# Second layer's down projection by seven block products, with weight blocks prepared during the first layer's

### What does this kernel compute?

```python
def conv_ffn(h, w_up, conv_w, conv_b, w_down):
    u = h @ w_up
    pad = CONV_WIDTH // 2
    u = lax.conv_general_dilated(
        u, conv_w[:, None, :].astype(u.dtype), window_strides=(1,), padding=((pad, pad),),
        dimension_numbers=('NWC', 'WIO', 'NWC'), feature_group_count=2 * D_FF) + conv_b
    g, val = jnp.split(u, 2, axis=-1)
    return (jax.nn.silu(g) * val) @ w_down
...
    for i in range(DEPTH):
        ...
        x = x + conv_ffn(rmsnorm(x, ffn_norm_g[i]), ffn_w_up[i], ffn_conv_w[i], ffn_conv_b[i],
                         ffn_w_down[i])
    return rmsnorm(x, final_norm_g)
```

### Which lines change?

In layer 1 the down projection is no longer done in 11 groups. The inner width is cut into six steps, five of four tiles and one of two. In each step the weights (two halves of inner features by even and odd output tiles) and the activations (two halves of inner features by two halves of positions) are 2x2 blocks, and seven products of sums and differences of blocks, four outputs each, stand in place of eight. The seven products are summed over the steps in seven places: three new buffers, and the four quarters of the residual, which is now held as even and odd tiles. Only in the last step are the seven sums combined into the four quarters.

The weight blocks of the five full steps are prepared in layer 0: during each of its down projection's first ten groups one pair of units is loaded, summed on VectorE, split on ScalarE, GpSimd and VectorE, and stored to DRAM. Those of the short step are loaded and prepared in layer 1's step 0. The differences of activation blocks are made on GpSimd. The squares for the final norm are taken from the quarters as they come.

```diff
--- before.py
+++ after.py
+STEPS = ((0, 2), (4, 1), (6, 2), (10, 2), (14, 2), (18, 2))
+SHORT = 1
+ORDER = ("P1", "P2", "P3", "P6", "P5", "P7", "P4")
+WEIGHT_AT = {"P1": 0, "P2": 2, "P5": 4, "P4": 6, "P7": 8, "P6": 10, "P3": 12}
+UNIT = 14
+FULL_UNITS = 4 * (len(STEPS) - 1)
...
+def sum_blocks(dve, buffers, summed, count):
+
+
+    def block(buf, at):
+        return buf[:, at:at + 2, :]
+
+    for i, (to, a, b, op) in enumerate(((8, 0, 4, ALU.subtract), (4, 4, 6, ALU.add), (10, 4, 0, ALU.subtract),
+                                        (12, 2, 10, ALU.subtract))):
+        for j, buf in enumerate(buffers):
+            if i:
+                dve.wait_ge(summed, count + 2 * i + j - 1)
+            dve.tensor_tensor(block(buf, to), block(buf, a), block(buf, b), op).then_inc(summed, 1)
...
+class Prepare:
...
+    def load(self, sp, i):
+        for j in range(2):
+            need(sp, self.stored[j], 32 * i)
+            step, q = (2 * i + j) // 4, (2 * i + j) % 4
+            first = STEPS[step + (step >= SHORT)][0]
+            for r in range(2):
+                sp.dma_start(self.raw[j][:, 4 * r:4 * r + 4, :],
+                             self.source[first:first + 4, :, 2 * q + r, :].rearrange("a p m -> p a m")) \
+                  .then_inc(self.loaded[j], 16)
+
+    def store(self, sp, i):
+        for j in range(2):
+            sp.wait_ge(self.lo_done[j], i + 1)
+            for z, part in enumerate((self.high[j], self.low[j])):
+                sp.dma_start(self.dest[2 * i + j, z], flat(part).bitcast(F32)).then_inc(self.stored[j], 16)
+
+    def wait_stored(self, eng, j):
+        eng.wait_ge(self.stored[j], 32 * self.pairs)
+
+    def sums(self, dve, i):
+        for j in range(2):
+            dve.wait_ge(self.loaded[j], 32 * i + 32)
+        sum_blocks(dve, self.raw, self.summed, 8 * i)
+
+    def split_high(self, act, i):
+        for j in range(2):
+            act.wait_ge(self.summed, 8 * i + 7 + j)
+            act.activation(self.high[j][:], self.raw[j][:], ACT.Copy).then_inc(self.hi_done, 1)
+
+    def split_low(self, eng, i, j):
+        eng.wait_ge(self.hi_done, 2 * i + j + 1)
+        eng.tensor_tensor(self.low[j][:], self.raw[j][:], self.high[j][:].bitcast(F32), ALU.subtract) \
+           .then_inc(self.lo_done[j], 1)
...
+        def block_hi(act, n):
+            s, name = n // 7, BLOCK[ORDER[n % 7]]
+            act.wait_ge(tiles_loaded[s % 2], tiles_count(s))
+            if name in DIFFERENCES:
+                act.wait_ge(y_diff, 4 * s + DIFFERENCES.index(name) + 1)
+            if n < B_RING:
+                act.wait_ge(prod, product_no(PAIRS - 1, FREE[n]))
+            else:
+                act.wait_ge(acc_ready, 4 * (n - B_RING) + 4)
+            act.activation(parts_of(n)[0], quarter(s, name), ACT.Copy).then_inc(y_hi_done, 1)
+
+        def block_lo(pool, n):
+            pool.wait_ge(y_hi_done, n + 1)
+            hi, lo = parts_of(n)
+            pool.tensor_tensor(lo, quarter(n // 7, BLOCK[ORDER[n % 7]]), hi.bitcast(F32), ALU.subtract).then_inc(y_lo_done, 1)
+
+        def tiles_count(s):
+            return 16 * sum(2 * size for i, (_, size) in enumerate(STEPS[:s + 1]) if i % 2 == s % 2)
+
+        def difference(pool, s, name):
+
+
+            i = DIFFERENCES.index(name)
+            minuend, subtrahend = {T1: (T1, B11), T2: (T2, T1), T3: (T2, B11), T4: (B21, T2)}[name]
+            if name == T1:
+                pool.wait_ge(tiles_loaded[s % 2], tiles_count(s))
+            else:
+                pool.wait_ge(y_diff, 4 * s + i)
+                pool.wait_ge(y_lo_done, 7 * s + {T2: 3, T3: 1, T4: 2}[name])
+            pool.tensor_tensor(quarter(s, name), quarter(s, minuend), quarter(s, subtrahend), ALU.subtract).then_inc(y_diff, 1)
...
+        def place(name, q):
+
+
+            return {"P1": lambda: sum1[:, q, :], "P5": lambda: sum5[:, q, :], "P6": lambda: sum6[:, q, :],
+                    "P2": lambda: x_part(2 * q, 0), "P3": lambda: x_part(2 * q, 1), "P7": lambda: x_part(2 * q + 1, 1),
+                    "P4": lambda: x_part(2 * q + 1, 0)}[name]()
...
+            def load_weights(n):
+                slot, at, first = ring(n) % W_RING, P * WEIGHT_AT[ORDER[n % 7]], 4 * (n // 7 - (n // 7 > SHORT))
+                for z in range(2):
+                    sp.dma_start(weights[slot][z].rearrange("p (u e) m -> p u (e m)", e=2).bitcast(F32),
+                                 prepared[first:first + 4, z, :, at:at + 2 * P].rearrange("u p c -> p u c")) \
+                      .then_inc(weights_loaded[slot], 16)
+
+            def load_short():
+                for u in range(2):
+                    for r in range(2):
+                        for a in range(2):
+                            k, to = 4 * u + r, 4 * r + 2 * a
+                            sp.dma_start(short_raw[:, u, to:to + 2, :], down_dram[STEPS[SHORT][0] + a, :, k:k + 3:2, :]) \
+                              .then_inc(short_loaded, 16)
+
+            def load_x(odd):
+                for k in range(odd, KT, 2):
+                    sp.dma_start(x_out(k), x_dram[:, k, :]).then_inc(x_back[k], 16)
...
+            if prepared is not None:
+                sp.wait_ge(lo_done, block_no(PAIRS - 1, "A22"))
+                load_tiles(1)
+                store_y(PAIRS - 1)
+                sp.wait_ge(prod, product_no(PAIRS - 1, "P4"))
+                load_weights(3)
+                load_x(1)
+                load_short()
+                full = [n for n in range(PHASES) if n // 7 != SHORT]
+                for n in full[W_RING:]:
+                    sp.wait_ge(acc_ready, 4 * full[ring(n) - W_RING] + 4)
+                    if n in TILES_WITH:
+                        s = TILES_WITH[n]
+                        sp.wait_ge(y_lo_done, 7 * s - 7)
+                        load_tiles(s)
+                    load_weights(n)
+                return
             for k in range(KT):
                 sp.dma_start(x_out[:, k, :], x_dram[:, k, :]).then_inc(x_back[k], 16)
             store_y(PAIRS - 1)
+            prepare.load(sp, 0)
 
             def fetch(g, s):
                 sp.wait_ge(d_hi, 4 * g - 4)
@@ -1026,12 +1254,16 @@
                 load_y(g, s)
                 load_down(g, s)
 
-            with sp.Fori(1, (GROUPS - 1) // 2) as i:
-                fetch(2 * i, 0)
-                fetch(2 * i + 1, 1)
-            fetch(GROUPS - 1, 0)
-            if ahead:
-                ahead.load(sp, last_use)
+            fetch(2, 0)
+            for i in range(prepare.pairs):
+                if i + 3 < GROUPS:
+                    fetch(i + 3, (i + 3) % 2)
+                prepare.store(sp, i)
+                if i + 1 < prepare.pairs:
+                    prepare.load(sp, i + 1)
+            ahead.load(sp, last_use)
+            for j in range(2):
+                prepare.wait_stored(sp, j)
...
+                for n in range(3, PHASES):
+                    block_hi(act, n)
+                    if n == 8:
+                        act.wait_ge(y_stored, 16 * PAIRS)
+                        for u in range(2):
+                            act.wait_ge(short_summed, 7 + u)
+                            act.activation(short_hi[:, u], short_raw[:, u], ACT.Copy).then_inc(short_hi_done, 1)
...
+                prepare.split_high(act, g - 1)
...
+            for k in range(KT - 1):
+                if k in (0, 2):
+                    prepare.wait_stored(act, k // 2)
+                act.wait_ge(acc_added, ADDS * (GROUPS - 1) + 2 * k + 2)
+                unscaled_high(act, unscaled, k)
+                if k == 0:
+                    ahead.split_high(act, last_use)
+                if 0 < k < KT - 2:
+                    unscaled_square(act, unscaled, k - 1)
...
+                if not begin:
+                    prepare.split_low(pool, g - 1, 0)
...
+                    if m == 3 and not end:
+                        prepare.sums(dve, g)
+                    if m == 6 and not end:
+                        prepare.split_low(dve, g, 1)
...
+            for n in range(PHASES):
+                s, name = n // 7, ORDER[n % 7]
+                last = s == len(STEPS) - 1
+                for q in range(4):
+                    o, to = 4 * n + q, place(name, q)
+                    dve.wait_ge(acc_ready, o + 1)
+                    psum = out_bank(o)
+                    if s == 0 and name in ("P1", "P5", "P6"):
+                        dve.tensor_copy(to, psum).then_inc(acc_added, 1)
+                        continue
+                    if s == 0 and name in ("P2", "P3"):
+                        dve.wait_ge(x_back[2 * q], 16)
+                    if s == 0 and name == "P4":
+                        dve.wait_ge(x_changed, q + 1)
+                    if last and name == "P5":
+                        dve.wait_ge(combined, 5 + q)
+                    if last and name == "P7":
+                        dve.wait_ge(c21_old, 1 + q)
+                    if last and name == "P4":
+                        dve.wait_ge(c21_two, 1 + q)
```

(156 more changed lines are left out.)

133 lines of the change are left out of this document (98 added, 35 removed).

### Where does the old version spend its time?

The page is one execution under the profiler, slowest core; times in us unless marked ns, Lnnn a source line. Parts: engine busy times, 40 slices in busy tenths (PEclk is TensorE's granted clock), DMA queues, the critical chain, the costliest instruction groups (busy, mean ns, idle before and its releaser), DMA issues. The chain is left out here.

```text
span 2795.4 us, 40167 instructions
## 1 busy us (share of the span) xinstructions
PE 2716.6 (97%) x13996; PEld 2265.4 (81%) x13996; DVE 1748.1 (63%) x2463; ACT 1317.1 (47%) x2035; POOL 1391.5 (50%) x1065
## 2 busy tenths in 40 slices
PE   8999999999999999999999999999898999999998
PEld 7788888887778888888877888887786888888886
DVE  6677777772764454555577777778428554455554
ACT  5577777772444444411245555555425444443112
POOL 1355555553687777644322222221247777775444
PEclk9999999999999999999999999999899999999998
DMA  3000000004122122522020000000321222125221
GB/s 140 25 10 10 8 8 8 18 1 160 52 91 87 70 90 90 204 91 101 34 115 29 33 31 31 31 23 24 158 106 38 91 90 85 72 104 197 92 89 60
DMA packets 54391, 195.34 MB, mean 70 GB/s; under 512 B 6544, under 2 KB 9872, under 8 KB 53776
## 3 DMA queue, kind: packets, MB, share of 16 engines
q1 hardware_dynamic: 54288, 193.95, 18.6%
HBM read 148.84 MB, written 45.09 MB: 69 GB/s over the span
## 5 line engine op out<-in xcount | busy, mean ns | idle before, releaser
L1332 PE MATMUL ffn_ps<-ffn_b,weights_hi 128*128 128x512 f32 x704 | 275.3, 391 | 9.3 <-DVE ffn_conv L1267 2.9
L1334 PE MATMUL ffn_ps<-ffn_b,weights_lo 128*128 128x512 f32 x704 | 274.2, 389 | 0.0
L1333 PE MATMUL ffn_ps<-ffn_b,weights_hi 128*128 128x512 f32 x704 | 274.2, 389 | 0.0
L1208 POOL TENSOR_TENSOR ffn_y_lo<-ffn_y_raw,ffn_y_hi 128x1024 fp32r<-128x1024 f32 x44 | 107.1, 2457 | 236.0 <-ACT ffn_y_hi L1129 236.0
L799 POOL TENSOR_TENSOR up_local_lo<-up_sums,up_local_hi 128x512 fp32r<-128x512 f32 x126 | 170.2, 1353 | 105.1 <-ACT up_local_hi L794 105.1
L409 POOL TENSOR_TENSOR weights_lo<-weights_raw,weights_hi 128x1024 fp32r<-128x1024 f32 (+2 forms) x64 | 124.5, 1949 | 191.3 <-ACT weights_hi L404 191.3
L2549 ACT ACTIVATE dif_p<-dif_s,dif_neg_max 128x1024 f32<-128x1024 f32 x128 | 143.1, 1118 | 140.3 <-DVE dif_neg_max L2754 140.3
L1332 PE MATMUL ffn_ps<-ffn_b,up_local_hi 128*128 128x512 f32 x504 | 197.8, 392 | 7.3 <-POOL up_local_lo L799 6.3
L1333 PE MATMUL ffn_ps<-ffn_b,up_local_hi 128*128 128x512 f32 x504 | 197.3, 391 | 0.0
L1334 PE MATMUL ffn_ps<-ffn_b,up_local_lo 128*128 128x512 f32 x504 | 197.2, 391 | 0.0
L1129 ACT ACTIVATE ffn_y_hi<-ffn_y_raw 128x1024 fp32r<-128x1024 f32 x44 | 44.2, 1053 | 314.8 <-PE ffn_ps L1334 314.6
(11 more groups left out here) (420 smaller groups left out, 8170.7 us busy)
## 6 DMA issues: line engine op xcount, KB each, us to landing
weights_raw<-in_up SPq DMA_DIRECT2D x44, 512.0 KB, 3.3
up_raw<-in_up SPq DMA_DIRECT2D x44, 512.0 KB, 3.9
ffn_products<-ffn_conv SPq DMA_DIRECT2D x44, 512.0 KB, 2.6
ffn_y_raw<-ffn_products SPq DMA_DIRECT2D x44, 512.0 KB, 4.1
ffn_down_raw<-in_down SPq DMA_DIRECT2D x24, 512.0 KB, 6.6
weights_raw<-in_diff_qkv SPq DMA_DIRECT2D x23, 512.0 KB, 3.2
weights_raw<-in_down SPq DMA_DIRECT2D x20, 512.0 KB, 6.2
x_spill<-x_in SPq DMA_DIRECT2D x16, 512.0 KB, 3.7
```

Source lines behind the costliest of these rows:

```text
L1332: pe.matmul(out, hi, x_hi, start=start, stop=False, skip_group_check=True)
L1333: pe.matmul(out, hi, x_lo, start=False, stop=False, skip_group_check=True)
L1334: return pe.matmul(out, lo, x_hi, start=False, stop=stop, skip_group_check=True)
```

### How long did it take before?

| what | value |
|---|---|
| median of 3 runs | 2798.03 us |
| the profiled execution's own time | 2797.17 us |
| its span in the trace | 2795.4 us |
| TensorE matmuls | 2716.6 us busy, 97% of the span, 13,996 matmuls |
| VectorE | 1748.1 us, 63% |
| ScalarE | 1317.1 us, 47% |
| GpSimd | 1391.5 us, 50% |
| HBM read and written | 148.84 MB and 45.09 MB |

### What happened to the run time?

The edit cost 1.0% of the run time.

The changed kernel takes 2827.19 us (median of 4 runs, 2821.89 to 2828.49) against 2797.22 us before. The ratio is 1.0104, with a 95% interval of 1.0086 to 1.0121: 30 us slower. The profiled execution, 2821.89 us, was the fastest of the four; its span of 2820.1 us is 24.7 us longer than that of the trace before. The trace explains these 24.7 us. The other 5 us separate single executions and are not seen in it.

What follows compares the result with a forecast made beforehand. The prediction took TensorE to bound both down projections. Its terms, −29.8 + 21 + 4 + 9 + 2 = +6 us, gave 2,804 us, range 2,772 to 2,832 us.

Steps and rivals of the forecast that it cites:

- The gain: Layer 1's down projection: 132 fewer matmuls at 0.226 us each, 29.8 us saved, all on the path.
- The first layer's sum: Layer 0's down projection: 21 us of TensorE waits over ten preparation rounds plus 4 us at the next phase.
- each round in series: Layer 0's preparation: sums, splits, stores, then next loads take 24 to 25 us a round against a group's 21.7.
- TensorE's waits in the rounds: Layer 0's ten preparation rounds: VectorE's in-order waits for loads reach TensorE, 21 us in all.
- the last group: End of layer 0: ScalarE may overwrite staging buffers only after the last stores, delaying the next phase 4 us.
- the second layer's: Layer 1's down projection: about 9 us of TensorE stops in step 0 and 2 us for the final squares.
- the tail: End of layer 1: 28 small matmuls for the squares instead of 12, costing 2 us.
- The short step: Layer 1, step 0: VectorE waits for loads and makes low parts late, stopping TensorE about 9 us.
- The rate of VectorE beside GpSimd: Preparation on VectorE: eight 128x256 sums take about 3.4 us, scaled from measured rows.
- the way to the other side: Layer 0: better-overlapping stores let rounds fit 21.7 us, no loss there, about 2,779 us; chance of faster 0.37.

### Why was the prediction right in its direction and too small in its size?

**The main cause.** The kernel is 30 us slower because the preparation in layer 0 costs 24 us, and in layer 1 the stops of TensorE take back what the seven products save. With the preparation's stores made in only two of its ten rounds, the kernel took 2802.9 us instead of 2827.2, though all loads, sums and splits were still done. With the preparation in two rounds, the short step unprepared and four additions of GpSimd cut to one column it took 2782.2 us, 14.9 us less than the kernel before.

**The gain was sized right.** The prediction took 132 matmuls off the path at 0.226 us each, 29.8 us. No run shows this number alone. The run of 2782.2 us fits it: there the part from the second attention's output projection to the final mean is 18.2 us shorter than before (754.1 against 772.3), while its trace still has a 5.2 us wait for weights and one of 0.5 us for VectorE, 1.9 us of matmuls at half clock behind the first, and 3.6 us more in the final squares (from the last large matmul to the mean 7.6 us, 4.0 before). 18.2 + 5.2 + 0.5 + 1.9 + 3.6 = 29.4.

**The first layer's sum came out right, 25 us forecast and 24.0 measured, but by luck: its parts did not.** The prediction had each round in series: sums, high part, low part, stores, and only then the next loads, 24 to 25 us against a group of 21.7. The ten rounds came 22.96 to 24.53 us apart, 23.3 on average. In the ninth the compute part was 8.4 us until the first store, where 9 to 10 were assumed, and stores with the next loads 14.6, where 15 were (until the last store landed 10.9 us, forecast 8.8; the last loads 3.6). So the mechanism is as forecast, but TensorE's waits in the rounds were 10.1 us rather than 21. In their place the last group cost more than the 4 us forecast: a further wait of 3.0 us and 5.0 us more before the next phase, because ScalarE waited 6.8 us for the last stores and 5.4 us for the weights loaded behind them. With the tenth round left out the last group lost nothing, and the kernel took 2814.2 us. Behind the two longest stops, 2.4 and 3.0 us, matmuls followed each other at 0.43 us instead of 0.227, which cost 3.7 us, a term the prediction did not have. 10.1 + 3.0 + 5.0 + 3.7 make 21.8 of the 24.0 us; the other 2.2 lie at the edges of the nine stops, where matmuls do not overlap. One part was forecast twice too large, and the others made up for it.

**The step that failed is the second layer's: 11 us were forecast (9 for two stops in step 0, 2 in the tail), and about 30 came.** It has four parts.

- The short step. VectorE waits in order for that step's loads after the second product, and makes its low parts after step 0. This was forecast as a mechanism. But the loads landed after VectorE had been idle for 9.98 us, the sums took 5.41 us rather than 3.4, and the low parts 6.48 us rather than 4. The stops were 7.0 and 7.2 us. With this step's tiles used as loaded both went, and the kernel took 2810.5 us.
- The rate of VectorE beside GpSimd. The prediction scaled VectorE's times from additions with one input in PSUM and one in SBUF. For two inputs in SBUF they hold only where GpSimd is idle: eight 128x256 sums took 2.77 us in layer 0 with GpSimd idle (687 ns for 512 columns give 2.7; the forecast had 3.4) and 5.41 us in layer 1 with GpSimd at work. In the ninth round GpSimd's low part ran from 1370.39 to 1374.47, and VectorE's began at 1372.42 and ended at 1376.35, 1.88 us after GpSimd's end: as if it had first stood until then. The run in which the four neighbouring additions of GpSimd were cut shows GpSimd as the cause: VectorE's eight 128x512 additions went from 9.29 to 4.91 us. The Trainium skill, SBUF — State Buffer, section "SBUF: two separate sides", says that an operation of VectorE with two SBUF inputs and one of GpSimd that reads SBUF take a shared pair of ports as an exclusive lock, each for its whole instruction. The traces agree with it: the 3.93 us low part ended 1.88 us after GpSimd's instruction, and a low part of the same shape took 2.04 us where GpSimd did not stand in its way.
- The combining and the squares. The prediction priced the tail as 28 small matmuls instead of 12, 2 us. It left out that VectorE makes eight additions in one piece before it empties the next banks. That stopped TensorE for 4.8 us before the last product. The squares were sized too small as well: behind the last large matmul the mean came 4.3 us later than before the change (8.3 us against 4.0). Each small matmul leaves two records 0.11 us apart, so 16 more are 3.5 us; in the last 16 records the distance is 0.21 us, 1.6 us more, and the granted clock from 2798 to 2802 us is 0.50. The kernel before had 0.7 us of gaps there that are gone.
- The clock. After each of the three stops of 4.8 to 7.2 us the matmuls followed each other at 0.43 us instead of 0.227, for some 3 to 6 us. Windows over these matmuls show a granted clock of 0.50 to 0.53 (2612 to 2617, 2785 to 2791 and 2586 to 2590 us), the level of 1.2 GHz, against 1.00, the level of 2.4 GHz. Counted over the stretch of large matmuls the slower distances are 6.7 us. The Trainium skill, TensorE: Matmul & The Clock Gate, section "What's actually happening", has these two levels, the lower one after idle time; the traces agree with it.

In sum: from its first to its last large matmul layer 1's down projection took 238.1 us after 241.9. The 132 matmuls saved 29.9, the stops took back 19.0, the slower distances 6.7 and the edges of the three stops 0.5, so 3.7 were left, and the squares took 4.3. With 0.5 us less ahead of the down projection the stretch from the output projection to the mean is 772.3 us in both traces.

**What was forecast as the way to the other side**, that a round fits into a group because the stores overlap better, did not happen. Each of the two units of a round has one staging buffer, and its next loads waited until its stores had landed; only the first unit's loads overlapped with the second's stores. Without the stores the rounds come every 21.77 us.

**What stays open.** The median lies 5 us above the profiled execution, and no trace shows these 5 us. The wait for the weights of layer 1's fifth product, 4.3 to 5.2 us once VectorE no longer stops TensorE, was not tried by itself. Nor was a preparation whose next loads need not wait for the stores.

### What carries over to other kernels?

Work put into the shadow of a tight loop costs nothing only if its whole serial round is shorter than the loop's period: load, compute, store, and the wait of the next load for the store when they share a buffer. Look for it at the end as well, where the next phase wants the same memory. When VectorE and GpSimd both work on SBUF, price VectorE's operations with two SBUF inputs from rows in which GpSimd is busy. A stop of TensorE of some 5 us costs more than itself, because the matmuls behind it run at half clock: 1.4 to 2.8 us more after each of the three longest here.

### What did the runs show of the hardware that was not expected?

A VectorE operation with two SBUF inputs took about twice its own time beside GpSimd: 9.29 against 4.91 us for eight 128x512 additions, 5.41 against 2.77 us for eight 128x256 sums.

A short stop of TensorE was not followed by the lower clock: behind seven stops of 0.9 to 1.3 us the granted clock stayed at 1.00. Behind stops of 2.4 and 3.0 us it fell to a mean of 0.66 over 5 us, but with the stores made in only two rounds stops of 2.6 and 2.2 us were followed by no matmul at 0.43 us.

Issuing a load kept SyncE's queue longer when the DMA engines were busy. Four loads of 256 KB in runs of 512 B were issued in 2.03 us where no store was under way; eight of 128 KB, also in runs of 512 B, took 6.96 us while the engines moved 401 to 410 GB/s. It is not only the short runs: the first 896 KB store of a round took 0.34 us to issue, and the fourth, behind the other three, 1.25 us. The 6.13 us of the four loads in a round with stores are for the greater part a wait: 3.4 us of them SyncE stood until the second unit's stores had landed.
